# Idle-time products for TensorE in the prologue, and the mixer's last normalisation moved from VectorE to ScalarE and GpSimd

**Trace summary.** How to read it: one execution, slowest core, us unless ns; L and a number is a source line. 1 busy time by engine, 2 the same in 40 slices (tenths; PEclk the granted TensorE clock), 3 DMA queues, 4 the chain that set the end, 5 groups by cost and what they waited for, 6 DMA issues and landing times.

```text
span 1673.4 us, 24337 instructions; the slowest of 8 cores (1656.7 to 1673.4 us)
## 1 busy us (share of the span) xinstructions
PE 1586.1 (95%) x8387; PEld 731.5 (44%) x8528; DVE 1237.2 (74%) x1765; ACT 859.6 (51%) x1583; POOL 517.2 (31%) x737
## 2 busy tenths in 40 slices
PE   1789899999999999998899999999999999999997
PEld 1334444444444444443344444444444444444443
DVE  2154776777777776779979688698697796986986
ACT  2365627282727273724627537357275374473560
POOL 1142232323232324322305315224044053151340
PEclk9899999999999999999999999999999999999999
DMA  9897665757584766977522222112222211222101
GB/s 171 157 192 184 161 165 116 179 123 177 107 193 105 181 130 168 209 200 184 192 73 70 69 89 88 51 63 89 76 76 77 88 64 51 89 89 64 63 1 63
DMA packets 102778, 196.06 MB, mean 117 GB/s; under 512 B 39600, under 2 KB 60336, under 8 KB 100784
## 3 DMA queue, kind: packets, MB, share of 16 engines
q1 hardware_dynamic: 90256, 151.77, 31.1%
q0 software_dynamic: 7792, 38.54, 14.5%
q10 hardware_dynamic: 4608, 4.20, 0.8%
HBM read 180.53 MB, written 56.13 MB: 141 GB/s over the span
## 4 chain that ended last, share of the span: by engine, by line
PE 81%; DMA 8%; DVE 7%; issue 1%; SPq 1%; ACT 1%; POOL 0%; ACTq 0%; DVEq 0%; POOLq 0%
PE ps L711 32%; PE ps L565 19%; PE ps L725 18%; PE ps L627 6%; PE ps L604 3%; PE ps L576 2%; DMA sb_taps<-glu 2%; DMA sb_ada_b<-wada 2%; DMA glu<-sb_glu 2%; SPq L317 1%; DMA sb_xr<-x 1%; DMA sb_x<-x 1%; DVE sb_sc L1197 1%; DVE sb_st L971 1%; DVE sb_yg L1197 1%
## 5 line engine op out<-in xcount | busy, mean ns | idle before, releaser
L711 PE MATMUL ps<-sb_hT,sb_wup 128*128 128x512 bf16 x2760 | 608.9, 380 | 14.4 <-DVE sb_sc L1197 11.3
L711 PEld LDWEIGHTS ps<-sb_hT,sb_wup 128*128 128x128 bf16 x2816 | 275.4, 98 | 346.5 <-DVE sb_sc L1197 14.9
L565 PE MATMUL ps<-sb_hT,sb_win 128*128 128x512 bf16 x1759 | 398.2, 382 | 8.3 <-DVE sb_g1b L1102 3.0
L725 PE MATMUL ps<-sb_wdn,sb_gT 128*128 128x512 bf16 x1380 | 304.0, 379 | 2.7 <-POOL sb_gT L1367 1.2
L565 PEld LDWEIGHTS ps<-sb_hT,sb_win 128*128 128x128 bf16 x1792 | 175.9, 98 | 221.9 <-issue 10.4
L1367 POOL TENSOR_TENSOR sb_gT<-sb_yg,sb_sc 128x512 bf16<-128x512 f32 x176 | 224.8, 1279 | 78.8 <-ACT sb_yg L934 78.7
L725 PEld LDWEIGHTS ps<-sb_wdn,sb_gT 128*128 128x128 bf16 x1408 | 137.6, 98 | 167.8 <-issue 2.2
L948 ACT ACTIVATE sb_yg<-ps,sb_cols 128x512 f32<-128x512 f32 x176 | 137.4, 781 | 70.7 <-PE ps L711 70.5
L1356 POOL TENSOR_TENSOR sb_mg<-sb_sc 128x512 bf16<-128x512 f32 x64 | 105.6, 1651 | 176.9 <-DVE sb_sc L1047 176.8
L948 ACT ACTIVATE sb_sc<-ps,sb_cols 128x512 f32<-128x512 f32 x176 | 136.0, 773 | 42.9 <-PE ps L711 35.8
L1194 DVE SCALAR_TENSOR_TENSOR sb_sc<-ps,sb_cols,sb_sc 128x511 f32<-128x511 f32 x176 | 130.9, 744 | 26.0 <-ACT sb_stash L951 24.6
(11 more groups left out here) (109 smaller groups left out, 1550.0 us busy)
## 6 DMA issues: line engine op xcount, KB each, us to landing
sb_xr<-x SPq DMA_DIRECT2D x64, 512.0 KB, 6.4
sb_xs<-x SPq DMA_DIRECT2D x60, 512.0 KB, 3.8
sb_taps<-glu SPq DMA_DIRECT2D x128, 135.0 KB, 5.7
x<-sb_xr SPq DMA_DIRECT2D x32, 512.0 KB, 3.8
out<-sb_xs SPq DMA_DIRECT2D x31, 512.0 KB, 2.6
wsc<-wff POOLq DMA_DIRECT2D x21, 512.0 KB, 6.8
sb_win<-win POOLq DMA_DIRECT2D x14, 512.0 KB, 34.6
sb_wup<-wsc SPq DMA_DIRECT2D x14, 512.0 KB, 10.5
```

The lines of the kernel that those rows point to most:

```text
L565: mm = e.matmul(ps[:, b, :], lhsT=win[:, k, kc, :], rhs=hT[it % 2][:, kc, :], start=(kc == 0), stop=(kc == KC - 1))
L711: mm = e.matmul(ps[:, b, :], lhsT=wup[n][:, w, kc, :], rhs=hT[0][:, kc, :], start=(kc == 0), stop=(kc == KC - 1))
L725: mm = e.matmul(ps[:, b, :], lhsT=gT[:, n, s * P:(s + 1) * P], rhs=wdn[:, n, h * 512:(h + 1) * 512], start=(n == 0), stop=(n == NFF - 1))
```

**Timings so far.**

- measured, three runs: 1678.0, 1686.54 and 1979.73 us, median 1686.54
- the profiled execution: 1674.93 us, span of its slowest core 1673.4 us
- spans of the eight cores: 1656.7 to 1673.4 us
- busy share PE, DVE, ACT, POOL: 95%, 74%, 51%, 31%
- granted clock of the slowest core: 0.988 of full speed
- chain that ended last: PE 81%, DMA 8%, DVE 7%
- one MLP operation of VectorE on a chunk (four per chunk): 744 to 748 ns

**Task.**

```python
D_MODEL = 1024; SEQ = 4096; CONV_K = 31; FFN_K = 3   # D_FF = 2816
mod = silu(c) @ w_ada + b_ada
sh1, sc1, g1, sh2, sc2, g2 = split(mod, 6)
h = layer_norm(x) * (1 + sc1) + sh1
a_val, a_gate, u_pool, gate_a, gate_b = split(h @ w_in)
ya = causal_dwconv(a_val * sigmoid(a_gate), w_dw_a, b_dw_a)        # 31 taps
ya = silu(layer_norm(ya, ln_a_g, ln_a_b)) @ w_pw_a
yb = grouped(causal_multiscale_pool(u_pool)) @ w_pool * pool_scale
mix = (sigmoid(gate_a) * ya + sigmoid(gate_b) * yb) @ w_out
x = layer_norm(ALPHA * x + g1 * mix, ln1_g, ln1_b)
h = layer_norm(x) * (1 + sc2) + sh2
v, gt = split(causal_dwconv(h @ w_up, w_dw_f, b_dw_f))             # 3 taps
f = (gelu(gt) * v) @ w_down
x = layer_norm(ALPHA * x + g2 * f, ln2_g, ln2_b)
```

**Patch.** Four calls of a new function, `idle_products`, give PE 8, 6, 16 and 12 matmuls on the identity matrix, into banks that nobody reads before they are overwritten: before and after the last modulation product, before the convolution, and before the first branch of the first tile. In the first MLP tile, the norm of the mixer's last four blocks is applied by ScalarE (scale and shift, after chunks 5, 7, 9, 11) and GpSimd (times gain after chunks 6, 8, 10, 12, plus bias after 7, 9, 11, 13). VectorE keeps the statistics of the result, after chunks 9, 11, 13, 15, and what rests on them follows later. The hunks that only declare signals are left out.

```diff
...
@@ -320,7 +320,7 @@
 
         def store_x1(it, s):
             r0 = it * T + s * P
-            e.wait_ge(*v_ap.at(it, 2 * s + 1))
+            e.wait_ge(*(v_ap.at(it, 2 * s + 1) if it < last else p_ap.at(0, 2 * s + 1)))
             e.dma_start(out=x1_d[r0:r0 + P, :], in_=xr[s][:, :]).then_inc(q_x1[s].sem, 16)
 
         def load_up(n):
@@ -541,6 +541,13 @@
             mm.then_inc(t_rg.sem, 1)
             free[bank_mod] = v_rg.at(m, 0)
 
+        def idle_products(count, b):
+
+            if b in free:
+                e.wait_ge(*free[b])
+            for _ in range(count):
+                e.matmul(ps[:, b, :], lhsT=identb[:, :], rhs=wt[:, 0:16, :], start=True, stop=True)
+
         def transposes(it):
 
             for q, b in enumerate(banks_tr):
@@ -637,7 +644,10 @@
         mod_half(1, 0, ada_b, A[1])
         transposes(0)
         mod_half(0, 1, ada_a, B[0])
+        e.wait_ge(*v_wt.at(0, 3))
+        idle_products(8, A[0])
         mod_half(1, 1, ada_b, B[1])
+        idle_products(6, A[0])
         for it in range(nt):
             for c in range(4):
                 pair = glu_pair[c]
@@ -658,7 +668,7 @@
                 gate(it, 0)
                 gate(it, 1)
             else:
-                e.wait_ge(*v_wt.at(0, 3))
+                idle_products(16, E[0])
             for c in range(4):
                 conv(it, c, conv_bank[c])
             if it == 0:
@@ -674,6 +684,7 @@
                 mix_out(it - 1, 3)
             gate(it, 2)
             if it == 0:
+                idle_products(12, E[0])
                 e.wait_ge(q_wpw.sem, 16)
                 e.wait_ge(q_wpool.sem, 16)
             branches(it, 0)
@@ -917,7 +928,7 @@
                     modulate(1)
 
 
-        norm_after = ((8, 10, 16, 18), (8, 10, 12, 14))
+        norm_after = ((8, 10, 17, 19), (8, 10, 12, 14))
 
         def modulate2(it):
             for kc in range(KC):
@@ -951,9 +962,14 @@
                     e.activation(out=stash[:, ch, :], in_=ps[:, b, T - 2:T], func=AF.Copy).then_inc(a_stash.sem, 1)
                 if n > 0:
                     gelu(it, n - 1)
+                if it == 0 and n in (5, 7, 9, 11):
+
+                    s = (n - 5) // 2
+                    e.activation(out=xr[s][:, :], in_=xr[s][:, :], func=AF.Identity, scale=rs1[:, s:s + 1],
+                                 bias=nb0[:, s:s + 1])._wait_ge(*v_nb0.at(nt, 0)).then_inc(a_hat.sem, 1)
                 if it == 0 and n == 3:
                     rstd(a_ln1, last, 0, lnt[:, 1, :], mv1[:, :, 1], rs1[:, :], v_ln1.at(last, 11))
-                if it == 0 and n == 13:
+                if it == 0 and n == 17:
                     rstd2(1, last - 1, nt)
                 if it < last and n in norm_after[it > 0]:
                     normalise2(it + 1, norm_after[it > 0].index(n))
@@ -1202,11 +1218,14 @@
                     for s in range(NSUB):
                         mix_res(last, s)
                         mix_norm(last, s)
-                if it == 0 and n in (4, 6, 8, 10):
-                    mix_apply(last, n // 2 - 2)
-                if it == 0 and n in (5, 7, 9, 11):
-                    mix_stats(last, n // 2 - 2)
-                if it == 0 and n == 14:
+                if it == 0 and n == 4:
+                    e.scalar_tensor_tensor(out=nb0[:, :], in0=mv1[:, :, 0], scalar=-1.0, in1=rs1[:, :], op0=ALU.mult,
+                                           op1=ALU.mult)._wait_ge(*a_ln1.at(last, 1)).then_inc(v_nb0.sem, 1)
+                if it == 0 and n in (9, 11, 13, 15):
+                    s = (n - 9) // 2
+                    e.wait_ge(*p_ap.at(0, 2 * s + 1))
+                    mix_stats(last, s)
+                if it == 0 and n == 18:
                     shift2(1, last - 1, nt)
             if it == 0:
                 e.wait_ge(q_ln2.sem, 32)
@@ -1380,6 +1399,14 @@
                     load_down(5)
                 if n > 0:
                     product(n - 1)
+                if it == 0 and n in (6, 8, 10, 12):
+                    s = (n - 6) // 2
+                    e.tensor_tensor(out=xr[s][:, :], in0=xr[s][:, :], in1=ln1[:, 0, :], op=ALU.mult)._wait_ge(
+                        *a_hat.at(0, s)).then_inc(p_ap.sem, 1)
+                if it == 0 and n in (7, 9, 11, 13):
+                    s = (n - 7) // 2
+                    e.tensor_tensor(out=xr[s][:, :], in0=xr[s][:, :], in1=ln1[:, 1, :], op=ALU.add)._wait_ge(
+                        *p_ap.at(0, 2 * s)).then_inc(p_ap.sem, 1)
             product(NFF - 1)
             if it < last:
                 w0t = cols[:, C_WDWF:C_WDWF + 2 * NFF]
```

More of the change, by code:

```diff
@@ L214, in build_nc @@
     a_ln1, a_ln2, a_ln0, a_lnf = sig("a_ln1", 2), sig("a_ln2", 2), sig("a_ln0", 4), sig("a_lnf", 8)
-    a_ht = sig("a_ht", 8)
+    a_ht, a_hat = sig("a_ht", 8), sig("a_hat", 4)
     a_mod, a_up, a_stash, a_gelu = sig("a_mod", 8), sig("a_up", 44), sig("a_stash", 44), sig("a_gelu", 22)
@@ L227, in build_nc @@
     p_set, p_head, p_win, p_fix = sig("p_set", 3), sig("p_head", 1), sig("p_win", 10), sig("p_fix", 8)
-    p_merge, p_carry, p_g, p_next = sig("p_merge", 8), sig("p_carry", 44), sig("p_g", 22), sig("p_next", 4)
+    p_merge, p_carry, p_g, p_next, p_ap = sig("p_merge", 8), sig("p_carry", 44), sig("p_g", 22), sig("p_next", 4), sig("p_ap", 8)
     def u_col(base, j, ch):
```

**Forecast.** The prediction took TensorE to bound nearly the whole span, so its idle or slow places count. From 1682.3 us, 10.5 us (first MLP tile) and 2 us (prologue), together 12.5 us, give about 1670 us, range 1659 to 1683.

**Effect.** Change in run time: -0.62%.

The kernel takes 1669.17 us (median of six runs, 1665.18 to 1675.35) against 1682.89 us before (six runs, 1677.96 to 1979.73). The ratio to the kernel before is 0.9938 with a 95% interval of 0.9919 to 0.9956, that is 0.6% or about 10 us faster. In every ratio here the runs in which one die ran at a lower clock are left out, such as the one of 1979.73 us, without which the median before is 1680.09 us. The profiled execution took 1668.03 us, its slowest core 1666.5 us.

A forecast was written before the change was run, and what follows sets the result against it.

The forecast's parts named there:

- The wait for VectorE: First MLP tile: taking eight norm passes off VectorE removes nearly all of TensorE's 11.3 us wait, 9 to 12 us, term 10.5.
- GpSimd as the strongest way to the other side: First MLP tile: GpSimd's slow passes put it 20 us behind, TensorE waits, 1685 us or more; no separate chance given.
- The prologue: Before the first tile's branches: products keep the clock up, 1.5 us at first projections, none at convolution, 2 at branches; 2 counted.
- the discount: Prologue: later stages wait for transfers again, so only 2 us of the clock's 3.5 us were counted.
- The sum: Whole kernel: 10.5 us from the first MLP tile and 2 us from the prologue, 12.5 us gained.

**Why the prediction held as a whole, and which term missed.**

**The main cause.** The kernel became faster, 1669.17 us against 1680.09 us in the median, because VectorE no longer applies the mixer's last LayerNorm during the first MLP tile, where TensorE had waited for it. With the moved norm alone the kernel took 0.9927 of the time before (0.9903 to 0.9951), with the whole change 0.9938 (0.9919 to 0.9956), with the idle-time products alone 1.0001 (0.9985 to 1.0017).

**The wait for VectorE: right.** I forecast that nearly all of the 11.3 us for which TensorE waited for VectorE's last tap there would go, 10.5 us by my term. From the first up product to the first down product the median core took 100.6 us before and 90.3 us after, a gain of 10.3 us, where TensorE's own work is 89.9 us. The reason held as well, the sum of VectorE's work against TensorE's 3.46 us a chunk: with two of the four blocks given back to VectorE the stretch was 95.4 us, with all four 99.9 us, though the statistics stayed at their later places. In core 1 before, VectorE was busy for 94.8 of 98.9 us of the stretch; in core 0 after, for 84.2 of 89.8 us.

The closeness of 10.3 to 10.5 is partly luck. The 11.3 us were those of one core, core 0, in which a block of `x` had come 6.2 us late; the two cores without such a delay waited 6.7 us and took 98.9 us for the stretch, so the norm itself was worth about 9 us. I also wrote of eight passes as if each took 2.18 us: five did, three took 1.27 us, 14.7 us together. And after the ninth chunk VectorE, by my own figures, falls behind by 2.2 us, not 2.4.

**GpSimd as the strongest way to the other side: it did not come.** I had feared passes of 2.7 to 4.6 us, and 20 us of arrears. Each pass took 2.37 us, with a product of 1.28 us some 3.65 us per chunk against 3.46 us, and after eight passes GpSimd was waiting for work again: in no core was it more than 2.8 us behind ScalarE's GELU, and from chunk 14 on it was 0.1 us behind. TensorE was not held at the up products by it. Three cores, the slowest among them, did wait 2.8 to 4.3 us for `gT` at the first down product, but by then GpSimd was itself waiting for ScalarE, and ScalarE for VectorE. The Trainium skill, "GPSIMD Engine Reference", section "Elementwise — side-by-side cycle accounting", gives 4497 ns for an addition of 2048 float32 columns, half of which is 2.25 us for 1024 columns as an estimate; the trace's 2.37 us is 5% above it. VectorE's taps, with one input from PSUM, kept their 748 ns beside it.

The next lines show GpSimd after, core 6, near the end of these passes (start, length, [idle before]):

```profile
798.33 1.26 POOL L1386 TENSOR_TENSOR sb_gT<-sb_yg,sb_sc 128x512 bf16<-128x512 f32 x1
799.56 2.36 POOL L1408 TENSOR_TENSOR sb_xr<-sb_xr,sb_ln 128x1024 f32<-128x1024 f32 x1
801.88 1.27 POOL L1386 TENSOR_TENSOR sb_gT<-sb_yg,sb_sc 128x512 bf16<-128x512 f32 x1
803.48 1.28 POOL L1386 TENSOR_TENSOR sb_gT<-sb_yg,sb_sc 128x512 bf16<-128x512 f32 x1 [0.33 <-ACT sb_yg L945]
```

**The prologue: the step that missed.** I counted 2 us for the products, of 3.5 us that the clock would give back: 1.5 us at the first projections and 2 us at the branches. (All moments here are medians over the cores.) The first 1.2 us did appear, the last projection started at 64.9 us instead of 66.1 us, and were gone at the next step, since the first convolution product waited for its taps and started at 72.5 us against 71.9 us. The first branch started at 98.8 us against 98.7 us, since it waits for ScalarE and VectorE. From there to the last branch product of the tile it took 30.8 us instead of 32.4 us, so the higher clock did give back 1.5 us, but that product started only 0.6 us earlier, at 129.9 us. The second tile's convolution, which again waits for taps, ended at 179.5 us against 176.5 us. With the products alone the time did not move, 1.0001; the interval leaves room for 2.5 us of gain at most, so the time alone does not exclude my 2 us, and it is the moments above that show none of it kept. I was right that the convolution would not end earlier: with 36 products in place of 16 its clock was 1.00 in every core between 70 and 80 us, and its last product still started at 82.5 us against 82.6 us. What failed is the discount: I took off some of the clock's worth for later waits and, as far as these runs resolve it, should have taken off all. Each stage of this stretch begins with a wait that TensorE's clock does not end: for a transfer at the projections and at both convolutions (in core 0 before, the DMA share was 0.97 to 1.04 in five of the seven windows of 10 us from 40 us on), for ScalarE and VectorE at the branches. That the waits of the second tile took back what the branches had gained is argued from the order of the moments; from core to core they differ by more than the gain.

**The sum.** 12.5 us were forecast, 10.5 and 2. The stretch gave 10.3 and the prologue nothing that can be measured, and the ratio of 0.9938 makes about 10 us. The forecast of 1670 us came so close to 1669.17 us because I started from 1682.3 us, the middle of two runs, where the median of five is 1680.09 us: 2 us too much at the start and 2 us too much gain cancelled. That is luck.

**What to carry to other kernels.**

Where one engine's work over a stage exceeds TensorE's, compare the sums over the whole stage: here taking work away helped, and moving it to a later place within the stage did not. Before filling idle time to hold TensorE's clock, look at what ends each wait: if it is a transfer, or another engine's result, whose time does not depend on the work that would be quicker, the fill buys nothing. When a norm is to leave VectorE, scale and shift fit one pass of ScalarE (1.24 us for 1024 columns here), and gain and bias two of GpSimd (2.37 us each), as long as that engine has about as much room per chunk.

**What I had not expected of the hardware.**

**A pass of VectorE waits for GpSimd.** VectorE applies the norm of a block in two passes over `xr`. The second took 2.17 us, where both passes of the MLP's own norm took 1.28 us at the same shape. The timelines of VectorE and GpSimd show why. With all four blocks on VectorE and the statistics late, core 0:

```profile
773.20 1.27 DVE L1005 SCALAR_TENSOR_TENSOR sb_xr<-sb_xr,sb_mv,sb_ln 128x1024 f32<-128x1024 f32 x1
774.51 2.17 DVE L1007 SCALAR_TENSOR_TENSOR sb_xr<-sb_xr,sb_rs,sb_ln 128x1024 f32<-128x1024 f32 x1
```

```profile
774.09 1.52 POOL L1382 TENSOR_TENSOR sb_gT<-sb_yg,sb_sc 128x512 bf16<-128x512 f32 x1 [1.61 <-ACT sb_yg L945]
```

GpSimd's product was issued during the first pass and took 1.52 us instead of 1.27; the second pass, issued at 774.51 us, ended 1.1 us after the product (776.68 against 775.61), nearly as if it had begun only at its end. The kernel before shows the same in all its 256 blocks (32 in each of eight cores), for `gT` and for the mixer's product `mg` alike. A GpSimd product issued during a first pass always ended 1.12 to 1.14 us after that pass, so that it took 1.50 to 1.53 us when issued late in it and up to 2.25 us when issued at its start; the second pass always ended 1.08 to 1.09 us after the product. And in the first of the last four blocks a product was already running when the first pass was issued, and that pass too took 2.18 us (core 1 before, VectorE, then GpSimd):

```profile
751.73 2.18 DVE L994 SCALAR_TENSOR_TENSOR sb_xr<-sb_xr,sb_mv,sb_ln 128x1024 f32<-128x1024 f32 x1
753.95 2.18 DVE L996 SCALAR_TENSOR_TENSOR sb_xr<-sb_xr,sb_rs,sb_ln 128x1024 f32<-128x1024 f32 x1
```

```profile
751.55 1.27 POOL L1367 TENSOR_TENSOR sb_gT<-sb_yg,sb_sc 128x512 bf16<-128x512 f32 x1 [3.98 <-ACT sb_yg L934]
753.53 1.51 POOL L1367 TENSOR_TENSOR sb_gT<-sb_yg,sb_sc 128x512 bf16<-128x512 f32 x1 [0.70 <-ACT sb_yg L934]
```

In the MLP's own norm GpSimd is idle, and both passes take 1.28 us. So a block cost VectorE 3.45 us and not 2.55, and the first of the last four 4.36 us before, 14.7 us for the four. The Trainium skill, "SBUF — State Buffer", section "Who interferes with whom", says that a VectorE instruction with two SBUF inputs contends with a GpSimd instruction that reads SBUF, and calls the shared port pair an exclusive lock in which issue order decides who blocks. The traces agree: the one issued later ends 1.08 to 1.14 us after the other, 0.1 to 0.2 us less than the 1.27 us that it takes alone. They also agree in that the taps, with one input in PSUM, kept 748 ns while GpSimd was busy for 20.0 of 20 us.

**The clock at a stage's start differs from core to core.** Between 40 and 50 us the granted clock of the eight cores lay between 0.54 and 1.00 before, and just so with the norm alone, neither of which has any products; with the products alone it lay between 0.79 and 1.00, and with the whole change, which has the same products, between 0.64 and 1.00. Ahead of the branches, between 90 and 100 us, it was 0.79 to 1.00 before and 1.00 in all cores with the products. The Trainium skill, "TensorE: Matmul & The Clock Gate", section "What's actually happening", says that the amount of work at the lower level varies from run to run for one kernel; the traces show such a spread from core to core of one run. One core's clock in one window is thus a poor price.

**What is left is a late transfer.** In the whole change five cores took 89.7 to 90.7 us from the first up to the first down product, and three 92.8 to 95.8 us. In those three VectorE had waited 6.0 to 9.3 us for blocks of `x` to be loaded for the residual, in the five at most 3.7 us. In core 6 this was

```profile
DVE sb_xr L1022 <- DMA sb_xr<-x: 8.3, 1, 8.3
```

and TensorE then waited 4.0 us for `gT` at the first down products. The other kernels with the norm moved show the same. Over the whole change, the one without products and the one with 36 products ahead of the convolution, 14 of 24 cores waited at most 3.7 us for `x` and took 89.8 to 90.7 us; the other ten waited 3.8 to 9.3 us and took 91.3 to 95.8 us. Before the change it was so too: 98.9 us in the two cores without this wait, 104.0 and 104.9 us in the two with 6.2 and 6.9 us of it. That the late load causes the rest is argued from this and from the order of the traces; no kernel with an earlier load was run.
